# Stick-breaking heads: the low halves of six weight slabs made by VectorE at fixed places of its program, none by GpSimd

### What does this kernel compute?

```python
def stick_breaking_attention(q, k, v, valid):
    ...
        z = jnp.einsum('bqhd,bkhd->bhqk', q[:, q0:end], k[:, :end]) * scale
        mask = (s[None, :] < t[:, None]) & valid[None, :end]
        log_beta = jax.nn.log_sigmoid(z)
        log_1m = jnp.where(mask, log_beta - z, 0.0)
        rev = lax.cumsum(log_1m, axis=3, reverse=True)
        suffix = jnp.concatenate([rev[..., 1:], jnp.zeros_like(rev[..., :1])], axis=-1)
        w = jnp.where(mask, jnp.exp(log_beta + suffix), 0.0)
        outs.append(jnp.einsum('bhqk,bkhd->bqhd', w.astype(v.dtype), v[:, :end]))
    ...

def second_block(...):
    ...
        xn = rms_norm(h, norm_gain[l])
        proj = xn @ w_in[l]
        sb_q, sb_k, sb_v, sw_q, sw_k, sw_v, sb_z, sw_z, g_sb, g_sw = jnp.split(proj, offsets, axis=-1)
        o_sb = stick_breaking_attention(...)
        y_sb = (o_sb * jax.nn.silu(sb_z)) @ w_branch_sb[l]
    ...
```

### What does the change do?

For slabs 4 to 9 the subtraction goes from GpSimd to VectorE, at places fixed in its program: slab 4 behind the parts of query-key unit 2, slab 5 behind the low terms of head 0, slab 6 in head 0, slab 7 in head 3, slab 8 in head 4, slab 9 in head 6. GpSimd waits, before slab 10, until the low half of slab 9 is counted.

```diff
--- before.py
+++ after.py
@@ -69,6 +69,8 @@
                  [89, 93, 100, 101]
 
 DVE_SLABS = [20, 24, 28, 32]
+STICK_LOW_AT = {0: 6, 3: 7, 4: 8, 6: 9}
+STICK_DVE = [4, 5, 6, 7, 8, 9]
 TURNS_AT = [(), (0,), (1, 2), (3, 4), (5, 6), (7, 8), (9,), ()]
 GATE_STEPS = [1, 2, 3, 4, 6, 7, 8, 9, 11, 12, 13, 14, 16, 17, 18, 21, 24]
 
@@ -585,10 +587,10 @@
             pool.tensor_tensor(small2[0:META, 1:2], m, minus_half[0:META, 0:1], ALU.pow).then_inc(meta_root, 1)
             pool.wait_ge(slab_split, DEPTH * SLABS + 2 * RING)
             for j in range(2, 18):
-                if j in (13, 14):
+                if j in STICK_DVE or j in (13, 14):
                     continue
-                if j == 15:
-                    pool.wait_ge(slab_split, DEPTH * SLABS + RING + 15)
+                if j in (10, 15):
+                    pool.wait_ge(slab_split, DEPTH * SLABS + RING + j)
                 split2_lo(j)
             def window_gated(w):
 
@@ -1577,12 +1579,18 @@
                     last = low(kmp[o, mine, :], meta_key_columns(n)[r], kmp[r, mine, :])
                 last.then_inc(km_lo, 1)
 
+            def slab2_low(j):
+                dve.wait_ge(whi_done, DEPTH * SLABS + j + 1)
+                dve.wait_ge(slab_split, DEPTH * SLABS + RING + j)
+                low(wlo[j % RING][:], raw[j % RING][:], whi[j % RING][:]).then_inc(slab_split, 1)
+
             qk_parts(1)
             qk_parts(3)
             meta_keys_masked(0)
             qk_parts(0)
             meta_keys_lo(0)
             qk_parts(2)
+            slab2_low(4)
 
             def sb_read(h):
                 d = slice(64 * (h % 2), 64 * (h % 2) + 64)
@@ -1605,6 +1613,7 @@
 
             stick_softplus(0)
             terms_lo(0)
+            slab2_low(5)
             stick_gate(0)
             stick_gate(1)
             for h in range(8):
@@ -1617,6 +1626,8 @@
                     terms_lo(h + 1)
                     if h < 4:
                         qk_parts(4 + h)
+                    if h in STICK_LOW_AT:
+                        slab2_low(STICK_LOW_AT[h])
                     if h == 1:
                         meta_keys_masked(1)
                     if h in (4, 5):
@@ -1668,11 +1679,6 @@
                 link(dve.tensor_tensor(by_head(a1), by_head(v), insert_dim(cs, 1, nh), ALU.mult))
                 link(dve.tensor_tensor(v, a1, a2, ALU.add))
 
-
-            def slab2_low(j):
-                dve.wait_ge(whi_done, DEPTH * SLABS + j + 1)
-                dve.wait_ge(slab_split, DEPTH * SLABS + RING + j)
-                low(wlo[j % RING][:], raw[j % RING][:], whi[j % RING][:]).then_inc(slab_split, 1)
 
             dve.wait_ge(tokw_copied, 3)
             rotate(tokm[:, 0, 0:128], rope_m[:, 0, :], rope_m[:, 1, :], META, None)
```

### What did one profiled run look like?

The page is one execution under the profiler, slowest core; times in us unless marked ns, Lnnn a source line. Parts: engine busy times, 40 slices in busy tenths (PEclk is TensorE's granted clock), DMA queues, the critical chain, the costliest instruction groups (busy, mean ns, idle before and its releaser), DMA issues.

```text
span 1015.7 us, 13806 instructions
## 1 busy us (share of the span) xinstructions
PE 982.3 (97%) x5015; PEld 824.1 (81%) x5015; DVE 618.0 (61%) x917; ACT 497.8 (49%) x887; POOL 265.0 (26%) x198
## 2 busy tenths in 40 slices
PE   6999999999999999999999999999999989999996
PEld 5988888787888888787788889888787768888885
DVE  4777678928777678928336586588558962212204
ACT  4445656525445656525457577423557972222222
POOL 2216100003216100003322031140325764224242
PEclk9999999999999999999999999999999999999999
DMA  8332201231432101241322020023310003323312
GB/s 282 115 106 77 70 22 43 83 125 56 136 116 91 55 21 43 83 152 34 122 83 83 1 71 24 33 83 102 105 58 7 27 16 104 104 84 104 125 41 83
DMA packets 66790, 80.44 MB, mean 79 GB/s; under 512 B 5520, under 2 KB 50704, under 8 KB 66720
## 3 DMA queue, kind: packets, MB, share of 16 engines
q1 hardware_dynamic: 64816, 76.64, 23.4%
q10 hardware_dynamic: 1904, 2.88, 0.8%
HBM read 77.42 MB, written 2.10 MB: 78 GB/s over the span
## 4 chain that ended last, share of the span: by engine, by line
PE 56%; issue 29%; DVE 7%; ACT 4%; POOL 2%; DMA 1%; POOLq 0%; ACTq 0%; DVEq 0%
PE ps L1837 15%; PE ps L1839 15%; PE ps L1838 15%; DVE pwt L1516 2%; PE ps L1888 1%; PE ps L1890 1%; PE ps L1889 1%; PE ps L2175 1%; DVE wr L1613 1%; DVE yw L1732 1%; ACT whi L894 1%; PE ps L2323 1%; DMA x<-in_x 1%; POOL small L533 1%; POOL small L535 1%
## 5 line engine op out<-in xcount | busy, mean ns | idle before, releaser
L578 POOL TENSOR_TENSOR wlo<-raw,whi 128x2048 fp32r<-128x2048 f32 (+1 forms) x27 | 119.8, 4436 | 293.2 <-ACT whi L894 293.2
L1837 PE MATMUL ps<-whi,hhi 128*128 128x512 f32 (+1 forms) x320 | 116.4, 364 | 3.6 <-DVE wlo L1191 1.3
L1839 PE MATMUL ps<-whi,hlo 128*128 128x512 f32 (+1 forms) x320 | 114.9, 359 | 0.0
L1838 PE MATMUL ps<-wlo,hhi 128*128 128x512 f32 (+1 forms) x320 | 114.8, 359 | 0.0
L1837 PE MATMUL ps<-hhi,whi 128*128 128x512 f32 x288 | 113.3, 393 | 0.0
L1838 PE MATMUL ps<-hlo,whi 128*128 128x512 f32 x288 | 112.3, 390 | 0.0
L1839 PE MATMUL ps<-hhi,wlo 128*128 128x512 f32 x288 | 112.3, 390 | 0.0
L894 ACT ACTIVATE whi<-raw 128x2048 fp32r<-128x2048 f32 (+1 forms) x35 | 63.6, 1816 | 94.0 <-PE ps L1839 93.9
L660 ACT ACTIVATE whi<-raw 128x2048 fp32r<-128x2048 f32 (+1 forms) x29 | 52.2, 1800 | 72.8 <-PE ps L1839 72.8
L1191 DVE TENSOR_TENSOR wlo<-raw,whi 128x2048 fp32r<-128x2048 f32 (+1 forms) x29 | 63.6, 2192 | 35.9 <-ACT whi L660 35.1
L1888 PE MATMUL ps<-hhi,whi 128*128 128x512 f32 x192 | 78.2, 407 | 0.0
(11 more groups left out here) (310 smaller groups left out, 2332.4 us busy)
## 6 DMA issues: line engine op xcount, KB each, us to landing
raw<-in_w_in SPq DMA_DIRECT2D x42, 1024.0 KB, 5.3
raw<-in_w_out SPq DMA_DIRECT2D x12, 1024.0 KB, 5.0
raw<-in_w_in SPq DMA_DIRECT2D x10, 512.0 KB, 4.1
raw<-in_w_branch_swa SPq DMA_DIRECT2D x4, 1024.0 KB, 5.0
raw<-in_w_branch_sb SPq DMA_DIRECT2D x4, 512.0 KB, 3.4
x<-in_x ACTq DMA_DIRECT2D x3, 512.0 KB, 5.9
out<-x SPq DMA_DIRECT2D x3, 512.0 KB, 2.6
ws<-in_spatial_w SPq DMA_DIRECT2D x2, 512.0 KB, 6.7
```

What stands on the lines that cost most here:

```text
L578: pool.tensor_tensor(wlo[s][:, 0:n, :], raw[s][:, 0:n, :], whi[s][:, 0:n, :].bitcast(F32), ALU.subtract).then_inc(slab_split, 1)
L1837: pe.matmul(out_ap, lhsT=lhi(k), rhs=rhi(k), start=first and k == 0, stop=False, skip_group_check=True)
L1838: pe.matmul(out_ap, lhsT=lhi(k), rhs=rlo(k), start=False, stop=False, skip_group_check=True)
L1839: m = pe.matmul(out_ap, lhsT=llo(k), rhs=rhi(k), start=False, stop=last and k == n - 1, skip_group_check=True)
```

### What were the times without the change?

| what | us |
|---|---|
| median of 3 runs | 1018.24 (1016.79 to 1018.8) |
| the profiled execution | 1017.53 |
| its span | 1015.7 |
| TensorE busy (share of the span) | 982.3 (97%) |
| VectorE busy | 618.0 (61%) |
| ScalarE busy | 497.8 (49%) |
| GpSimd busy | 265.0 (26%) |

### What happened to the run time?

The kernel now needs 1.0% more time.

The kernel takes 1029.07 us (median of four runs, 1027.13 to 1031.03). The kernel before took 1017.64 us, the median with a fourth run beside the three of its table. So the change makes it 11.4 us slower, a ratio of 1.0103 with a 95% interval of 1.0087 to 1.0119. The span of the profiled execution is 1025.3 us, 9.6 more than before.

What follows compares the result with a forecast made beforehand. TensorE was taken to set the time. Its waits, 4.8 us for slab 4 and 1.3 for slab 6, less 0.2 for a later short cast, made 5.9 us slower: 1024.0 us, range 1021.3 to 1026.2.

Steps and rivals of the forecast that it cites:

- Slab 4 holds up TensorE for 4.8 us: Before the gate unit: VectorE makes the low half behind the fourth query-key unit's parts, so TensorE stands still about 4.8 us.
- Slab 6 adds 1.3 us: Before the scores of head 2: TensorE waits some 3 us where it waited 1.7, so 1.3 more.
- The shorter casts win next to nothing: Cast of 4.23 us beside GpSimd's subtraction shortens, buying only TensorE's waits already counted; 0.2 off for a later cast.
- Slabs 7, 8 and 9 cost 0: In heads 3, 4 and 6: VectorE is about 2 us ahead of need, so these slabs were given 0.
- a wait was priced at its length: In the stick-breaking stage: each microsecond by which TensorE is held is kept to the end.
- The sum of 5.9 us: Whole kernel: 4.8 for slab 4 plus 1.3 for slab 6 less 0.2 for a later short cast, 5.9 us slower.

### Why was the prediction wrong in size: the waits were right, their price in clock was left out?

**The main cause.** The change makes TensorE, which is busy for 97% of the span, stand still for the low halves of two slabs, and each of these stops is followed by a stretch at half clock. Of the 11.4 us (1017.64 to 1029.07 us, ratio 1.0103) about 6.2 are the waits and the remaining 5 or so are mainly the clock. In the profiled execution they are 6.2 of waits and 3.3 of clock, of 9.6. With the same waits filled by 30 matmuls whose results nobody uses, the granted clock stayed at 1.00 in the stage and the ratio fell from 1.0103 (1.0087 to 1.0119) to 1.0051 (1.0032 to 1.007): the filling took away about half of the loss, and 5.2 us by ratio were left. With slabs 4 and 6 given back to GpSimd and the other four kept on VectorE the time was that of the kernel before, ratio 1.0003 (0.9991 to 1.0014).

**Slab 4 holds up TensorE for 4.8 us: right.** The prediction read this from VectorE's fixed order: the subtraction stands behind the fourth query-key unit's parts, which end at 531.8 us, and takes 2.29 us. In the trace TensorE waited 4.66 us and its gate unit started 4.98 us later. It was GpSimd's freedom that counted: it began this half at 517.46 us and ended at 522.06, 7.3 us before TensorE asked for it, because it had nothing queued in front of it. The cost of 4.60 us there against 2.29 us on VectorE was no cost at all.

**Slab 6 adds 1.3 us: right in place and about right in size.** VectorE's subtraction stands between the query parts and the read that frees the bank for the scores of head 2. TensorE waited 3.19 us there, where it had waited 0.93 and 0.80, and fell back by 1.26 us more. That the forecast hit 1.3 owes something to rounding: its own terms, 8.4 us of the chain less 5.6 of TensorE's work, give a wait of 2.8 and so 1.1 more than the 1.7 before.

**The shorter casts win next to nothing: right.** The cast of head 0 fell from 4.23 to 0.83 us, as there was no GpSimd subtraction beside it. This ended the wait of 0.93 us before the sums of head 1, but the wait behind slab 6 then took it up. For a later short cast the forecast took off 0.2 us; 0.3 were seen, where a wait of 0.21 went. The busy time of VectorE stayed at 618 us, six subtractions paid for by such stalls. But TensorE had waited under 1 us at any point of the stage, so there was little to win; with the two early slabs back on GpSimd the other four moved slabs won nothing either.

**Slabs 7, 8 and 9 cost 0: nearly.** Behind slab 7 TensorE waited 0.57 us for the read of head 3, where it had not waited, and fell back by 0.7; slabs 8 and 9 gave no wait. The prediction had taken VectorE to be some 2 us ahead there against a subtraction of 2.29.

**The step that failed: a wait was priced at its length.** The sum of 5.9 us held waits alone and took TensorE's speed behind them as given. In the profile the granted clock was 1.00 at the wait's start and fell to the lower of its two levels, 1.2 instead of 2.4 GHz: the matmuls of 512 columns behind the 4.66 us of idleness stood 0.42 us apart, against 0.23 us when the engine comes from steady work. In that execution the two stretches lost 1.7 and 1.6 us. In the kernels with only one of the two waits left, the one stretch lost more, 2.9 us behind slab 6 and 2.7 behind slab 4, by the growth of the lag behind the kernel before (the clock was 0.76 over 14 us and 0.74 over 13 us there). By these figures two waits cost 3.3 to 5.6 us by clock, so 6.2 + 3.3 = 9.5 to 6.2 + 5.6 = 11.8 us in all, an estimate that holds the median of 11.4. The sum of 5.9 us therefore had its waits nearly right and put the clock, worth some 5 us, at nothing. The Trainium skill, page "TensorE: Matmul & The Clock Gate", section "What's actually happening", describes a gate with two rates, half while the engine has been idle and full once it has been busy; the trace agrees, with spacings of 0.42 and 0.23 us. The waits of 0.8 to 0.98 us in this stage never brought the clock down, those of 3.19 and 4.65 us did in every trace that had them unfilled: two of the one, two of the other.

**What stays open.** With the waits filled the time was 5.2 us above the kernel before by ratio (6.3 by medians), where 6.3 were expected, and with slab 6 alone back 5.4 by ratio (6.4 by medians) where at least 6.9 were; both expectations lie within the intervals, which are 3.9 us wide. Where in a run the stretch at half clock ends, and so whether it costs 1.6 or 2.9 us, no run here told. Nor is all of the clock's loss in a run due to this stage. The kernel before, unchanged, took from 1016.44 us (mean clock 0.997) to 1020.78 us (0.993) over 19 runs. In the traces with slab 6 given back and with the waits filled, the clock was 0.60 to 0.61 over 268 to 272 us, in the first block, behind a wait of 1.97 or 2.15 us that was 1.2 to 1.4 us long in the other traces and brought nothing down there. Behind a wait of 1.81 us near 830 us it fell to 0.66 over 5 us with the waits filled, and held at 1.00 in the kernel before and in the changed one behind the same wait. Where the slowest run of the changed kernel, 13.4 us above 1017.64 with a mean clock of 0.989, lost its time, no trace shows.

### What carries over to other kernels?

When work moves from an engine that idles to one with a full program, don't compare durations: compare the earliest moment at which each can start it with the moment at which the bottleneck engine asks for it. Work that GpSimd does in twice the time but 7 us before need was free here; the same work in VectorE's queue was as late as everything ahead of it. And price a stop of TensorE like those seen here (3.2 and 4.7 us) as its length plus a stretch at half clock, 1.6 to 2.9 us each, and look at the granted clock by stretches of 10 us, as the mean over the span (0.997 against 0.994) hides it.

### What did the runs show of the hardware?

- A VectorE cast of 128x1280 between SBUF tiles takes 0.83 us, and 3.87 to 4.23 us when it starts beside a GpSimd subtraction of 128x2048: each of the four ends 0.7 us after GpSimd does, having started 1.1 to 1.4 us after it. So nearly all of its 0.83 us are left when GpSimd is through: it is held rather than slowed in proportion. A VectorE operation that reads PSUM and SBUF ran at its 1.56 us for two beside the same subtraction. The Trainium skill, page "GPSIMD Engine Reference", section "Specifications", names the SBUF interface that the two engines share and for which VectorE instructions in a two-port mode or with two SBUF inputs contend; the durations of the cast agree with that if it runs in such a mode, which no run here shows by itself.
- The price by clock of one and the same wait varied between executions by nearly a factor of two (1.6 and 2.9 us behind the wait of 3.19 us), and a wait of 1.81 us brought the clock down in one trace and not in others.
